# Gate logits from a transposed product, unread matmuls on zeros, and a semaphore of their own for the parameters

### What is the reference?

```python
xn = _rmsnorm(x, pre_g)                      # x: (1, 1024, 1024) float32
proj = xn @ w_in
m_qk, m_v, m_g, m_o, m_z, a_q, a_k, a_v, a_z, g_merge = jnp.split(proj, cuts, axis=-1)
...
m_qk = jax.nn.silu(_centred_dwconv(m_qk, conv_w, conv_b))
...
gates = (m_g.reshape(B, S, 4, M_HEADS) + gate_b).astype(jnp.float32).transpose(2, 0, 3, 1)
i_fw, f_fw, i_bw, f_bw = gates[0], gates[1], gates[2], gates[3]
...
lf2 = jax.nn.log_sigmoid(jnp.concatenate([f_fw, jnp.flip(f_bw, -1)], axis=0))
h2 = _mlstm_chunkwise(q2, k2, v2, i2, lf2)   # both directions, running sums of lf2
...
o = _diff_attention(aq, ak, av, lam)
...
y = g_a * (h_a @ w_branch_m) + g_b * (h_b @ w_branch_a)
out = y @ w_out
return x + _rmsnorm(out, post_g)
```

### Which lines change?

The gate products swap their operands: the gate weights (32 columns) are stationary and 512 columns of x move, in two halves of 16 matmuls; the result, 32 rows by 512, goes to SBUF by ScalarE. Eight small matmuls then turn it, with a 33-row matrix moving that adds the high and low rows and, by a row of ones, the bias. TensorE also runs matmuls on the zeroed `b_rows` into a bank that nobody reads: 16 before the gain matmuls, 8 after, and 6 after each turned tile but one (42). The parameters and the gate weights signal two semaphores instead of one, and VectorE waits for the weights only before it splits them.

```diff
--- before.py
+++ after.py
...
@@ -235,6 +235,7 @@
         xe = sb("m_weights", [P, 2, S], at=m_scope)
         kin = sb("conv_in", [P, S + CONV], at=m_scope)
         ktan = sb("k_tanh", [P, S], at=m_scope)
+        gate_rows = kin[0:PARTS + 1, LEFT:LEFT + S]
         gain_diag = ktan[:].rearrange("p (k c) -> p k c", k=KT)
         ky = sb("conv_out", [P, S], at=m_scope)
         mask = sb("order_mask", [P, S], at=m_scope)
...
@@ -614,7 +618,13 @@
                 mm.then_inc(ring_done, 1)
 
 
-            pe.wait_ge(set_v.sem, set_v.after("ones"))
+            def keep_busy(count):
+
+                for _ in range(count):
+                    pe.matmul(ps[:, 3, :], brow[:, 0:P], brow[:, 0:HALF], start=True, stop=True)
+
+            pe.wait_ge(set_v.sem, set_v.after("zeros"))
+            keep_busy(16)
             pe.wait_ge(gain_v.sem, gain_v.after("diagonals"))
             for half in range(2):
                 mm = pe.matmul(ps[:, half, :], ones[:],
@@ -623,6 +633,7 @@
             mm.then_inc(gain_pe, 1)
             pe.wait_ge(gain_v.sem, gain_v.after("bias"))
             pe.matmul(ps[:, 2, OWN:OWN + GATES], ones[:], gate_diag[:], start=True, stop=True).then_inc(bias_pe, 1)
+            keep_busy(8)
 
             def x_transposes(t):
                 pe.wait_ge(x_norm, t + 1)
@@ -632,24 +643,27 @@
                     mm = pe.transpose(banks(4 + 2 * (t % 2))[:, k * P:(k + 1) * P], xraw[:, t, k * P:(k + 1) * P], ident[:])
                 mm.then_inc(x_turned, 1)
 
-            def gate_logits(t):
-                pe.wait_ge(x_lo, t + 1)
+            def gate_products(half):
+                pe.wait_ge(x_lo, (half + 1) * KT // 2)
+                if half == 0:
+                    pe.wait_ge(gain_a.sem, gain_a.after("gain"))
                 for k in range(KT):
                     for b in range(2):
-                        mm = pe.matmul(ps[:, 3, t * PARTS:(t + 1) * PARTS], xs[:, b, k, t * P:(t + 1) * P], wgs[:, k, :],
+                        mm = pe.matmul(ps[0:PARTS, half, :], wgs[:, k, :], xs[:, b, k, half * HALF:(half + 1) * HALF],
                                        start=(k == 0 and b == 0), stop=(k == KT - 1 and b == 1))
-                mm.then_inc(gates_pe, 1)
-
-            pe.wait_ge(ident_loaded, 16)
+                mm.then_inc(gates_pe.sem, 1)
+
             pe.wait_ge(wg_v.sem, wg_v.after("lo"))
-            x_transposes(0)
-            for t in range(1, KT):
+            for t in range(KT):
                 x_transposes(t)
-                gate_logits(t - 1)
                 if t == 2:
                     pe.wait_ge(own_v.sem, own_v.after("sum"))
                     pe.matmul(ps[:, 2, 0:OWN], ones[:], sq_o[:], start=True, stop=True).then_inc(own_stats, 1)
-            gate_logits(KT - 1)
+                if t == KT // 2:
+                    gate_products(0)
+                else:
+                    keep_busy(6)
+            gate_products(1)
 
             def m_queries(c):
                 name = ("mq", c)
@@ -659,8 +673,18 @@
                                  lambda b, k: xo[:, b, k, :], KT)
                 mm.then_inc(ring_done, 1)
 
+            def logits():
+                pe.wait_ge(gate_sum_v, 2)
+                pe.wait_ge(gain_a.sem, gain_a.after("bias"))
+                pe.wait_ge(gate_rows_a, 2)
+                for t in range(KT):
+                    mm = pe.matmul(ps[:, 5, 384 + t * GATES:384 + (t + 1) * GATES], gate_rows[:, t * P:(t + 1) * P],
+                                   gate_sum[:], start=True, stop=True)
+                mm.then_inc(gates_pe.sem, 1)
+
             pe.wait_ge(own_v.sem, own_v.after("lo"))
-            pe.wait_ge(gain_a.sem, gain_a.after("gain"))
+            pe.wait_ge(x_lo, KT)
+            logits()
             m_queries(0)
 
             pe.wait_ge(tri_p, 1)
@@ -674,7 +698,6 @@
 
             pe.wait_ge(gain_a.sem, gain_a.after("bias"))
             pe.wait_ge(own_a.sem, own_a.after("rstd"))
-            pe.wait_ge(dec_v.sem, dec_v.after("sum"))
             m_queries(1)
 
             pe.wait_ge(dec_v.sem, dec_v.after("b"))
@@ -949,13 +972,17 @@
             dve.memset(inside[:].rearrange("p (m t) -> p m t", m=MH)[:, :, 0:1], 0.0).then_inc(brow_set, 1)
 
             dve.wait_ge(ident_loaded, 16)
-            dve.wait_ge(small_loaded, 16 * 2)
+            dve.wait_ge(params_loaded, 16)
             for k in range(KT):
                 v = dve.tensor_scalar(gain_diag[:, k], ident[:], prm[:, V_PRE + k:V_PRE + k + 1], None, ALU.mult)
             v.then_inc(gain_v.sem, 1)
             chosen = ident[:].rearrange("p (k r m) -> p r k m", k=2, r=2)[:, :, :, 0:MH]
             dve.tensor_scalar(gate_diag[:].rearrange("p (r k m) -> p r k m", r=2, k=2), chosen, prm[:, V_GB:V_GB + 1], None,
                               ALU.mult).then_inc(gain_v.sem, 1)
+            dve.tensor_tensor(gate_sum[0:PARTS], ident[0:PARTS, 0:GATES], ident[0:PARTS, GATES:PARTS], ALU.add) \
+                .then_inc(gate_sum_v, 1)
+            dve.memset(kin[PARTS:PARTS + 1, LEFT:LEFT + S], 1.0).then_inc(gate_sum_v, 1)
+            dve.wait_ge(wg_loaded, 16)
             dve.tensor_copy(wgs[:, :, 0:GATES], wg[:]).then_inc(wg_v.sem, 1)
             dve.wait_ge(wg_v.sem, wg_v.after("hi"))
             low(wgs[:, :, GATES:PARTS], wg[:], wgs[:, :, 0:GATES]).then_inc(wg_v.sem, 1)
@@ -1041,13 +1068,9 @@
             inputs, forgets = logits[:, :, :, 0], logits[:, :, :, 1]
             half_cells = MH * KT
             fw, bw = slice(0, half_cells), slice(half_cells, 2 * half_cells)
-            dve.wait_ge(gates_pe, KT)
-            step(dve.tensor_reduce(logit[:], ps[:, 3, 0:KT * PARTS].rearrange("p (t a g) -> p t g a", t=KT, a=2), AX_X,
-                                   ALU.add))
-            after("sum")
-            dve.wait_ge(gain_a.sem, gain_a.after("bias"))
-            step(dve.tensor_tensor(logit[:], logit[:], g_bias[:].unsqueeze(1).to_broadcast([P, KT, GATES]), ALU.add))
-            after("bias")
+            dve.wait_ge(gates_pe.sem, gates_pe.after("logits"))
+            step(dve.tensor_copy(logit[:], ps[:, 5, 384:HALF].rearrange("p (t g) -> p t g", t=KT)))
+            after("logits")
             tmp = decay[:, 0].rearrange("p (t r m) -> p t r m", t=KT, r=2)
             step(dve.scalar_tensor_tensor(tmp, forgets, -1.0, forgets, ALU.mult, ALU.min))
             dve.wait_ge(dec_a.sem, dec_a.after("ln"))
@@ -1514,8 +1537,8 @@
                 act.wait_ge(st.sem, st.after("ln", c))
                 act.activation(t, t, ACT.Exp, scale=-1.0).then_inc(st.sem, 1)
 
-            act.dma_start(prm[:], params).then_inc(small_loaded, 16)
-            act.dma_start(wg[:], w_gates).then_inc(small_loaded, 16)
+            act.dma_start(prm[:], params).then_inc(params_loaded, 16)
+            act.dma_start(wg[:], w_gates).then_inc(wg_loaded, 16)
             act.preload_act_table_set("natural_log_exp_and_others")
 
             def x_square(t):
@@ -1532,12 +1555,18 @@
                 high(xs[:, 0, :, t * P:(t + 1) * P], banks(4 + 2 * (t % 2)).rearrange("p (k s) -> p k s", k=KT)) \
                     .then_inc(x_hi, 1)
 
+            def gate_copy(half):
+                cols = slice(half * HALF, (half + 1) * HALF)
+                act.wait_ge(gates_pe.sem, gates_pe.after(("first", "second")[half]))
+                act.activation(gate_rows[0:PARTS, cols], ps[0:PARTS, half, :], ACT.Copy).then_inc(gate_rows_a, 1)
+
             act.wait_ge(set_v.sem, set_v.after("eps"))
             x_square(0)
             act.wait_ge(gain_pe, 1)
             act.activation(gain[:], banks(0), ACT.Copy).then_inc(gain_a.sem, 1)
             act.wait_ge(bias_pe, 1)
-            act.activation(g_bias[:], ps[:, 2, OWN:OWN + GATES], ACT.Copy).then_inc(gain_a.sem, 1)
+            act.activation(gate_sum[PARTS:PARTS + 1], ps[PARTS:PARTS + 1, 2, OWN:OWN + GATES], ACT.Copy) \
+                .then_inc(gain_a.sem, 1)
             x_square(1)
             act.wait_ge(own_loaded, 16)
             act.activation(xo_f[:], xo_raw[:], ACT.Square).then_inc(own_a.sem, 1)
@@ -1556,6 +1585,7 @@
             act.wait_ge(own_v.sem, own_v.after("scaled"))
             high(xo[:, 0], xo_f[:]).then_inc(own_a.sem, 1)
             x_high(4)
+            gate_copy(0)
             x_square(6)
             x_high(5)
             x_square(7)
@@ -1563,6 +1593,7 @@
             high_part(1)
             x_high(6)
             x_high(7)
+            gate_copy(1)
 
             def q_copy(c):
                 done(("mq", c))
```

More of the change, by code:

```diff
@@ L219, in block_kernel @@
         gate_diag = sb("gate_bias_diagonal", [P, GATES], at=gain_scope)
-        g_bias = sb("gate_bias", [P, GATES], at=gain_scope)
+        gate_sum = sb("gate_sum_and_bias", [PARTS + 1, GATES], at=gain_scope)
         logit = sb("gate_logits", [P, KT, GATES], at=gain_scope)
@@ L330, in block_kernel @@
         own_loaded = sem("own_loaded")
-        small_loaded = sem("small_loaded")
+        params_loaded = sem("params_loaded")
+        wg_loaded = sem("wg_loaded")
```

(6 more changed lines are left out.)

### What did one profiled run look like?

The page is one execution under the profiler, slowest core; times in us unless marked ns, Lnnn a source line. Parts: engine busy times, 40 slices in busy tenths (PEclk is TensorE's granted clock), DMA queues, the critical chain, the costliest instruction groups (busy, mean ns, idle before and its releaser), DMA issues.

```text
span 619.5 us, 7170 instructions; the slowest of 8 cores (609.3 to 619.5 us)
## 1 busy us (share of the span) xinstructions
PE 550.0 (89%) x2961; PEld 480.6 (78%) x2961; DVE 238.0 (38%) x400; ACT 199.3 (32%) x304; POOL 106.1 (17%) x49
## 2 busy tenths in 40 slices
PE   2999999889686988899998999999999999995876
PEld 1899988667465877787888888898888888894755
DVE  3672244666762233212243152423342333511432
ACT  3672113543442223231133234323332333303411
POOL 0013311311031133310031014003310404001000
PEclk9555589999877988999999999999999999997979
DMA  8973215213428340565560223401360134039500
GB/s 234 344 232 93 68 35 169 52 51 103 130 66 226 102 136 34 176 219 171 187 227 11 103 72 105 164 1 35 119 221 2 35 110 149 14 79 308 190 2 34
DMA packets 32688, 74.44 MB, mean 120 GB/s; under 512 B 3088, under 2 KB 16144, under 8 KB 32656
## 3 DMA queue, kind: packets, MB, share of 16 engines
q1 hardware_dynamic: 26752, 69.95, 35.9%
q10 hardware_dynamic: 5904, 4.04, 2.4%
HBM read 67.17 MB, written 4.72 MB: 116 GB/s over the span
## 4 chain that ended last, share of the span: by engine, by line
PE 76%; DMA 7%; DVE 6%; ACT 5%; issue 3%; POOL 1%; SPq 1%; ACTq 0%; DVEq 0%
PE ps L591 50%; PE ps L599 15%; DMA w_raw<-pieces 4%; PE ps L639 4%; PE ps L632 2%; PE ps L833 2%; POOL w_split L561 1%; DMA wg<-w_gates 1%; ACT w_split L1498 1%; DMA w_raw<-x_normed 1%; DMA merge_bias_a<-b_merge 1%; DVE m_weights L1172 1%; PE ps L845 1%; SPq L516 1%; DVE conv_out L1027 1%
## 5 line engine op out<-in xcount | busy, mean ns | idle before, releaser
L561 POOL TENSOR_TENSOR w_split<-w_raw,w_split 128x1024 fp32r<-128x1024 f32 x39 | 95.2, 2452 | 406.6 <-ACT w_split L1498 406.6
L591 PE MATMUL ps<-x_split,w_split 128*128 128x512 f32 x576 | 134.8, 393 | 1.4 <-DVE g_b L1274 1.4
L591 PEld LDWEIGHTS ps<-x_split,w_split 128*128 128x128 f32 x576 | 108.0, 188 | 25.2 <-issue 2.2
L591 PE MATMUL ps<-w_split,x_split 128*128 128x256 f32 x768 | 94.1, 284 | 4.1 <-DVE v_split L919 4.1
L591 PEld LDWEIGHTS ps<-w_split,x_split 128*128 128x128 f32 x768 | 92.6, 192 | 6.5 <-issue 6.5
L1498 ACT ACTIVATE w_split<-w_raw 128x1024 fp32r<-128x1024 f32 x48 | 49.3, 1053 | 115.8 <-DMA w_raw<-pieces 83.9
L599 PE MATMUL ps<-w_raw,x_own_f 128*128 128x256 f32 x320 | 74.6, 389 | 10.3 <-DVE o_pair L1390 7.1
L599 PEld LDWEIGHTS ps<-w_raw,x_own_f 128*128 128x128 f32 x320 | 61.7, 195 | 20.9 <-issue 12.3
L591 PE MATMUL ps<-pT_m,w_split 128*128 128x512 f32 x192 | 50.1, 425 | 10.2 <-DVE m_gate L1161 6.4
L591 PEld LDWEIGHTS ps<-pT_m,w_split 128*128 128x128 f32 x192 | 39.3, 206 | 20.4 <-issue 10.8
L919 DVE TENSOR_TENSOR v_split<-ps,v_split 128x1024 fp32r<-128x1024 f32 x8 | 9.8, 1224 | 56.2 <-ACT v_split L1507 56.2
(11 more groups left out here) (228 smaller groups left out, 596.6 us busy)
## 6 DMA issues: line engine op xcount, KB each, us to landing
w_raw<-pieces SPq DMA_DIRECT2D x84, 512.0 KB, 5.7
late_raw<-pieces SPq DMA_DIRECT2D x12, 512.0 KB, 14.7
x_tiles<-pieces SPq DMA_DIRECT2D x8, 512.0 KB, 11.4
x_normed<-x_tiles SPq DMA_DIRECT2D x8, 512.0 KB, 6.1
w_raw<-x_normed SPq DMA_DIRECT2D x8, 512.0 KB, 5.9
branch_raw<-pieces SPq DMA_DIRECT2D x8, 512.0 KB, 6.7
turn_in<-k_f ACTq DMA_DIRECT2D x16, 64.0 KB, 2.1
k_f<-turn_in ACTq DMA_DIRECT2D x16, 64.0 KB, 4.1
```

Of the source, the lines that this page charges most:

```text
L561: pool.tensor_tensor(parts_of(piece)[:, 1], load_of(piece)[0][:], parts_of(piece)[:, 0].bitcast(F32), ALU.subtract).then_inc(w_low_pool, 1)
L591: mm = pe.matmul(dst, st(a, k), mv(b, k), start=(start and k == 0 and n == 0), stop=(stop and k == count - 1 and n == len(PASSES) - 1))
```

### How long did it take before?

| what | before |
|---|---|
| time of the profiled execution, span of its slowest core (core 3) | 621.35 us, 619.5 us |
| busy: TensorE, VectorE, ScalarE, GpSimd | 550.0, 238.0, 199.3, 106.1 us |
| gate products (L639), 128 matmuls | 28.5 us busy |
| first transpose starts; logits complete; keys start | 16.26; 57.69; 81.67 us |
| VectorE on the core's own rows, in the same stage | 2.02 us (L980), 2.22 us (L987) |
| landing: parameters, gate weights | 2.9, 6.8 us after issue |

### What did the forecast say?

TensorE was taken to set the pace from 16 us on. 7 to 8 us won by the logits and 10 in the queries, less 2 for weights, gave 15 at the keys; less one for the clock: 607 us, range 601 to 616.

### Did it help?

The kernel now needs 1.3% less time.

The changed kernel takes 613.24 us (median of 4 runs, 610.95 to 616.89); the kernel before, run beside it, took 621.57 us. The ratio is 0.9874 with a 95% interval of 0.9846 to 0.9903: 8.3 us, or 1.3%, faster.

What follows compares the result with a forecast made beforehand.

Steps and rivals of the forecast that it cites:

- the largest term of the sum: Query products before the keys: at the higher clock near 5 us each group, 10 us less.
- The tile stage: Turning of x: TensorE stops being the limit, last tile split near 44 us, logits near 50 instead of 57.7.
- The stalls that the forecast allowed for in a lump: Tile stage: unsized stalls beside VectorE's 20 us for eight tiles and some 6 for the core's own rows.
- The early semaphore: Start: gain diagonals near 4.5 instead of 8.13 us, first scaled tile near 13 instead of 14.83 us.
- queries at the higher clock: Both query groups before the keys: near 5 us each at the higher clock, 10 us less.
- a wait on the weights: Second queries: splitting of their second pair of weights, after the gates' logarithm on ScalarE, becomes the limit; 2 us given back.
- a clock that might fall: Queries: one us taken off for a clock late in rising or falling again.
- The strongest way to the other side: Clock stays low despite zeros: 66 unread matmuls of 0.43 us, tile stage some 6 us later, about 627 us; slower 0.08.

### Why was the prediction right in direction and short in size?

The forecast was 607 us, between 601 and 616: 14.3 us won. The kernel took 613.2 us and won 8.3. That this lies in the range is owed to its width; the largest term of the sum came in at a seventh of its size.

**The main cause.** The kernel is 8.3 us faster because TensorE no longer limits the turning of x. Before, the gate products with 32 moving columns kept it busy for 41.33 of 42 us at a granted clock of 0.51, and every tile took 5.04 us of its time. With 512 columns moving there are 32 of these products instead of 128, and the first queries start at 49.3 instead of 57.0 us (mean of the cores). The swap and the unread matmuls, without the early semaphore, gave the whole gain: 611.7 us, 0.9877 of the kernel before, against 0.9874 for the full change. The semaphore and the unread matmuls without the swap gave none: 620.0 us, a ratio of 0.9984 with an interval that holds 1, for in three of eight cores the clock fell in the tile stage and stayed down until every tile was turned. The semaphore alone moved the keys from 80.8 to 76.9 us (ratio 0.9945); semaphore and swap without unread matmuls, to 73.7 us (0.9913); everything, to 71.7 us (0.9874). The intervals of neighbours in this row overlap, and the parts don't add up, so a share for each can't be given. The swap with neither of the others was not run.

**The tile stage was forecast rightly.** The forecast put the split of the last tile near 44 us and the logits near 50; in the slowest core the last gate products, which wait for that split, start at 43.2 us, and the logits stand at 49.8. TensorE waits for VectorE there. The stalls that the forecast allowed for in a lump have a source it did not name: ScalarE waits 2.89 us for the first half of the gate products before it squares the next tile, and VectorE 2.69 us for the squares.

**The early semaphore was forecast rightly as an event, and gave nothing in the whole change.** The forecast had the gain diagonals near 4.5 us and the first scaled tile near 13; in the slowest core they came at 3.68 and 13.08. What moved the first tile was the clock: behind 16 unread matmuls the gain product starts at 10.04 instead of 9.94 us, but takes 1.88 instead of 3.73 us. The Trainium skill ("TensorE: Matmul & The Clock Gate", Part 1, What's actually happening) says that the low clock is the default state and activity releases it. The trace agrees: the 16 matmuls on zeros take 6.84 us, 427 ns each, and the eight behind the gain product 2.10 us, 262 ns each.

**The failed step: queries at the higher clock.** The forecast had both groups of query products at about 5 us instead of 10.3, gave back 2 us for a wait on the weights, put the keys at 66 us, and took off only 1 us for a clock that might fall. In seven of eight cores it fell between 48.9 and 51.4 us, at the first queries' start or within 2.4 us of it. In the slowest core the two groups took 9.66 and 10.24 us. Of the 10 us that the higher clock was to give, 1.4 came (mean of the cores: the first queries start 7.7 us earlier, the keys 9.1), and the keys started at 71.7 us. The one core that kept the clock through the first group, core 4, started its keys at 66.1 us, the forecast's figure, but by luck: its queries began 1 us earlier than forecast, the wait on GpSimd's part of the weights was 0.83 us instead of 2, and the second group took 8.28 us instead of 5, for the clock fell at 58.5. One such core of eight does nothing for the time either, which is that of the slowest.

**What brings the clock down.** The runs point to the stretch ahead of the queries rather than to the queries: the wait for the copy of the logits (0.77 us in the slowest core) and the 16 matmuls of 16 columns (1.93 us). When the waits on both sides of those 16 were filled with unbroken groups of unread matmuls, five of eight cores ran all 96 query matmuls at the higher level, 5.3 to 5.4 us a group. When the same two waits were filled but one unread matmul was put after each pair of the 16, all eight cores lost it at 51.2 to 54.0 us, before the first query. When the queries were mixed with unread matmuls and the stretch ahead was left alone, seven cores lost it at 48.3 to 51.2 us, much as without the mixing. But this is not the whole cause. In core 4 of the changed kernel it fell inside the second group, at 58.5 us, after the 0.83 us wait; with the swap undone, where no wait and no copy stand ahead of the queries, it fell at 48.9 to 49.8 us in five cores, behind gate products of 32 columns. Why cores with the same instructions part ways stays open. With the waits filled, core 1 kept the clock and core 4 lost it at 50.6 us, with the same durations from 28 us until then. They differ earlier: core 1's clock read 0.50 from 21.7 to 25.1 us, in the tile stage, and core 4's read 1.00. All five cores that ran their queries at the higher level had such a fall between 21 and 33 us, and the three that ran them at the lower one had none. In the changed kernel, in the one without the early semaphore and in the one with the mixed queries the three cores that kept the clock through the first queries had one too, but so had 13 that did not; of the seven cores without one none kept it. What links the two is not shown.

**The strongest way to the other side did not happen**, but a part of it did in an experiment. The forecast's danger was a clock that stays low while the unread matmuls stand in TensorE's order. With unread matmuls mixed into the queries, seven cores ran them at the lower clock, and the kernel took 624.8 us, a ratio of 1.0095 to the kernel before.

### What carries over to other kernels?

Where all cores must meet one time, count a higher clock as won only where every core keeps it; a gain that seven of eight cores lose is none. Taking short matmuls off an engine that is the limit worked here without the unread ones: with all of these left out, the queries still started 5.3 us earlier than before the change, together with the early semaphore. Unread matmuls were worth 2.0 us more at the keys where TensorE waited anyhow; mixed into the queries they made the kernel slower than it was before the change (624.8 us, a ratio of 1.0095). Before adding work on zeros in front of a matmul with a known consumer, compare its length with the moment at which the operands are ready: here 16 of them, 5.7 to 6.8 us long, cancelled what an earlier load had won. And when a product moves to the middle of a stage, look at who copies its result: here that copy held up ScalarE for 2.89 us.

### What did the runs show of the hardware?

**The level depends on what was before.** The same 48 matmuls with 132 moving columns run at whichever level they meet. In the kernel before, core 3's TensorE was at the lower one from 17 us on, busy without a gap, and stayed there until the keys at 81 us. With the waits ahead of the queries filled by unread matmuls, five cores were at the higher one and kept it through 11 us of the same queries. At the lower level, three of the query matmuls followed by one with 512 columns, over and over, did not lift it in 33 us, while the clock rose during the unbroken 512-column products of the keys in seven cores of the changed kernel, in its slowest core at 74.5 us, some 1.5 us after they start. Being busy in the trace did not by itself raise the clock here.

**A granted clock of 1.00 can be a missing record.** Core 1 of the kernel before, in its first queries, and core 1 of the kernel with the waits ahead of the queries filled by unread matmuls, in the same products:

```profile
59.00:68.00 9.00, 9.00 (x44) 9.00 (x43) 1.33 (x9) 2.40 (x4) 4.68 (x2) 1.00 0.31 90
```

```profile
52.00:62.00 10.00, 10.00 (x92) 10.00 (x91) 3.83 (x20) 1.09 (x4) 4.11 (x2) 1.00 0.30 105
```

Both read 1.00, but the one gets through 44 matmuls in 9 us (205 ns each), the other through 92 in 10 us (109 ns). The first ran at the lower level without a record of it, for that is the pace of the cores that read 0.50 (215 ns each in the slowest core); the mean clock of that core, 0.969 for a span of 616.4 us, is no better. Cores 2 and 4 of that execution read 1.00 in the same way. The Trainium skill ("TensorE: Matmul & The Clock Gate", Part 1, Seeing it yourself) warns that these events have been unreliable on trn2; the counts above bear that out. The durations of matmuls of one shape are the safer reading.
